# HGRN2 recurrence in a two-layer encoder: the masked scores of both directions summed on GpSimd before the product with the values

## The chip, the cores and the metric

One Trainium2 chip, one core. The metric is the device time of the whole kernel in microseconds (us), the median of several runs.

## The reference, cut to what matters

The program is a two-layer encoder on 512 tokens of width 1024. Layer 0 has a SwiGLU block, a neighbourhood attention and a second SwiGLU block; layer 1 has the same with an HGRN2 mixer in the middle. Only the mixer's recurrence is touched here. For each of 8 heads of width 128 it runs a chunked linear recurrence forwards and backwards over the tokens, in 8 chunks of 64 tokens:

```
def _gla_chunked(q, k, v, g):
    ...
    a = jnp.einsum('nbhtd,nbhsd->nbhts', q * jnp.exp(b - b_ref), k * jnp.exp(b_ref - b))
    a = jnp.where(tri, a, 0.0)
    o_intra = jnp.einsum('nbhts,nbhsv->nbhtv', a, v)
    ...
    _, o_inter = lax.scan(step, state0, (q_dec, k_dec, v, decay))
    return (o_intra + o_inter)...

    o_f = _gla_chunked(q, k_f, v, g_f)
    o_b = jnp.flip(_gla_chunked(jnp.flip(q, 1), jnp.flip(k_b, 1), jnp.flip(v, 1), jnp.flip(g_b, 1)), 1)
    o = o_f + o_b
    o = o * lax.rsqrt(jnp.mean(jnp.square(o), axis=-1, keepdims=True) + LN_EPS)
```

Both directions use the same values `v`, so the two products of masked scores and values, which are added in `o`, equal one product of the summed scores with the values.

## The kernel before

All matmuls of the large projections split their float32 operands in a high and a low part and run three products (lines 1383 to 1385). The program is a list of phases; the mixer is one phase (kind "hg") with one iteration for each of 8 heads, and in it TensorE runs five projection units for head i (`proj`, 24 matmuls of 512 columns each) and behind each unit one part of the recurrence of head i-1 (`hgrn`, line 1570). The order on every engine is written out by hand, and the engines meet by semaphores.

For head j and direction d the recurrence goes so:

- Part d (0 and 1): TensorE computes the scores of direction d into PSUM (line 1589), then turns the keys (line 1599).
- VectorE's `masked` (line 975) copies the scores inside the triangle to the tile `am[d]` in SBUF with one predicated copy (line 982); the rest of the tile was zeroed once. It waits for the scores (`a_mm`) and, before the tile may be written again, for the reads of the head before (`inter_mm`, line 980).
- Parts 1 and 2: TensorE computes the products of keys and values for each chunk (line 1611), and VectorE's `states` chains them to seven states for each direction (lines 994 and 997). `states` of direction 0 comes right after `masked` and `forget` of direction 1 (lines 942 and 947) in VectorE's order, `decay` (lines 954 to 973) stands around it, and the conversions of weights to their low parts (line 771) lie between.
- Part 3: TensorE multiplies the values by token `v_tok` with `am[0]` and then with `am[1]`, four blocks of 128 tokens each (line 1622), then adds states times decayed queries for seven chunks of each direction (line 1630), all in one PSUM bank; `inter_mm` rises once for each direction.
- Part 4: the mean square (line 1635), on which ScalarE and VectorE make the normed output.

GpSimd's queue in this phase is `gates` (line 1315), once for each head: the gated query (line 1318), the gated output gate (line 1322), and the decayed queries of both directions (line 1331), each behind its waits. SyncE issues the loads of the weights, one for each unit, when the slot is free.

After the last iteration the recurrence of head 7 is interleaved with the first products of the output projection (`out_part`, lines 1758 to 1771).

In the trace each float32 matmul without the split stands as two records, so the eight matmuls of line 1622 in one head are 16 records. Tile names in the rows are those of the memory: `h` is `v_tok` (and in other rows the normed output `on`), `sq` and `mean` are `qg[0]` and `qg[1]`, `zt` and `lg` are the keys, `e` is the tile `e1`.

Of the kernel before, what the change touches and what calls it, by code (L numbers as in the profile page):

```python
# [36 lines left out]
P = 128  # L37
ALU = mybir.AluOpType
# [7 lines left out]
T = 512  # L46
# [41 lines left out]
class Semaphores:  # L88

    def __init__(self, sem):  # L90
# [91 lines left out]
        self.qg_done = sem("qg_done")  # L182
        self.a_mm = sem("a_mm")
        self.am_ready = sem("am_ready")
        self.kkt_mm = sem("kkt_mm")
        self.kkt_ready = sem("kkt_ready")
        self.pp_mm = sem("pp_mm")
# [64 lines left out]
def build(nc, x_in, c_in, ada_w, ada_b, ln_g, ln_b, ffn_w_in, ffn_w_out, na_w_qkv, na_rpb, na_w_out,  # L252
# [3 lines left out]
    with ctx:  # L256
        def sb(name, shape, dt=F32, where=ctx):
            return where.enter_context(nc.sbuf_tensor(name, shape, dt))
# [36 lines left out]
        reg = ExitStack()  # L295
# [4 lines left out]
        reg = ExitStack()  # L300
# [8 lines left out]
        reg = ExitStack()  # L309
# [17 lines left out]
        reg = ExitStack()  # L327
        with reg:
            ohg_hi = sb("ohg_hi", [P, KT, T], F32R, where=reg)
            ohg_lo = sb("ohg_lo", [P, KT, T], F32R, where=reg)  # L330
            raw.append(sb("raw4", [P, KT, P], where=reg))
            w_hi.append(sb("w_hi4", [P, KT, P], F32R, where=reg))
            w_lo.append(sb("w_lo4", [P, KT, P], F32R, where=reg))
            q_raw = sb("q_raw", [P, T], where=reg)
            q_sig = sb("q_sig", [P, T], where=reg)
            v_raw = sb("v_raw", [P, T], where=reg)
            f_sig = [sb(f"f_sig{d}", [P, T], where=reg) for d in range(2)]
            gt_raw = sb("gt_raw", [P, T], where=reg)
            gt_sig = sb("gt_sig", [P, T], where=reg)
            gt = sb("gt", [P, T], where=reg)  # L340
            osq = sb("osq", [P, T], where=reg)
            hold = sb("hold", [P, 2], where=reg)
            kk = [zt[0], zt[1]]
            lg = [sb(f"lg{d}", [P, T], where=reg) for d in range(2)]
            cum = [sb(f"cum{d}", [P, T], where=reg) for d in range(2)]
            e1 = [sb(f"e1_{d}", [P, T], where=reg) for d in range(2)]
            am = [sb(f"am{d}", [P, T], where=reg) for d in range(2)]
            st = [sb(f"st{d}", [P, NCH - 1, P], where=reg) for d in range(2)]
            gam = [sb(f"gam{d}", [P, NCH], where=reg) for d in range(2)]
            gam_t = [sb(f"gam_t{d}", [P, NCH], where=reg) for d in range(2)]  # L350
            keep = [sb(f"keep{d}", [P, T], BF16, where=reg) for d in range(2)]
            tri = [sb(f"tri{d}", [P, P], U8, where=reg) for d in range(2)]
            tri_f = sb("tri_f", [P, P], where=reg)
            v_tok = h32[0]
            on = h32[1]
            kk_tok = [zsum, qsum]
            qg = [sq, mean]
            kk_early = [lg[0], lg[1]]

            def half_of(tile, d):  # L360
                return tile[:].rearrange("p (c t) -> p c t", t=CH)[:, :, d * (CH // 2):(d + 1) * (CH // 2)]
# [12 lines left out]
        ps = ctx.enter_context(nc.psum_tensor("ps", [P, 8, 512], F32))  # L374

        S = Semaphores(lambda name: ctx.enter_context(nc.semaphore(name)))
# [383 lines left out]
        def _(dve):  # L760
# [214 lines left out]
            def masked(j, d):  # L975
                n = j * 2 + d
                dve.wait_ge(S.am_zero, 3)
                dve.wait_ge(S.a_mm, n + 1)
                if not (isinstance(j, int) and j == 0):
                    dve.wait_ge(S.inter_mm, j * 2)  # L980
                nc.vector.memset(hold[:, d:d + 1], 0.0)
                nc.vector.copy_predicated(am[d][:].rearrange("p (a b) -> p a b", b=P),
                                          tri[d][:].rearrange("p (a b) -> p a b", a=1).to_broadcast([P, T // P, P]),
                                          ps[:, product_bank(j, d), :].rearrange("p (a b) -> p a b", b=P)).then_inc(S.am_ready, 1)
# [225 lines left out]
        def _(pool):  # L1210
# [73 lines left out]
            def hgrn_constants():  # L1284
# [27 lines left out]
                    pool.wait_ge(S.hconst, done)  # L1312
                nc.gpsimd.memset(tri_f[:, 0:1], 0.0).then_inc(S.am_zero, 1)

            def gates(i):
                later = not (isinstance(i, int) and i == 0)
                pool.wait_ge(S.ev_done, i * 5 + 4)
                nc.gpsimd.tensor_tensor(q_raw[:], q_raw[:], q_sig[:], ALU.mult).then_inc(S.qs_done, 1)
                pool.wait_ge(S.ev_done, i * 5 + 5)
                if later:  # L1320
                    pool.wait_ge(S.n2_done, i)
                nc.gpsimd.tensor_tensor(gt[:], gt_raw[:], gt_sig[:], ALU.mult).then_inc(S.gs_done, 1)
                for d in range(2):
                    n = i * 2 + d
                    lo = 1 - d
                    pool.wait_ge(S.qq_done, n + 1)
                    pool.wait_ge(S.gam_done, n + 1)
                    if later:
                        pool.wait_ge(S.inter_mm, n - 1)
                    part = lambda a: a.rearrange("p (c t) -> p c t", t=CH)[:, lo:lo + NCH - 1]  # L1330
                    nc.gpsimd.tensor_tensor(part(qg[d][:]), part(e1[d][:]),
                                            gam[d][:, lo:lo + NCH - 1].rearrange("p (a b) -> p a b", b=1).to_broadcast([P, NCH - 1, CH]),
                                            ALU.mult).then_inc(S.qg_done, 1)

            first = True
            for ph in phases:
                if ph.kind == "na":
                    pool.wait_ge(S.unit_done, ph.u0)
                    make_mask()
                    make_bias(0)  # L1340
                    with pool.Fori(1, ph.iters) as i:
                        make_bias(i)
                if ph.kind == "hg":
                    pool.wait_ge(S.unit_done, ph.u0)
                    hgrn_constants()
                    gates(0)
                    with pool.Fori(1, ph.iters) as i:
                        gates(i)
                if ph.kind == "out" and ph.last:
                    if first:  # L1350
                        restart_sums(0)
                        nc.gpsimd.memset(sq[:], 0.0).then_inc(S.qsum_done, 2)
                        nc.gpsimd.memset(zsum[:], 0.0).then_inc(S.zsum_done, 2)
                        pool.wait_ge(S.zsum_done, 2)
                        first = False
                    else:
                        restart_sums(ph.ln)
                    tiles = ph.body // ph.per_tile
                    with pool.Fori(0, ph.iters - 1) as i:
                        for j in range(tiles):  # L1360
                            add_up(ph, i, j, tiles)
                    for j in range(tiles - 1):
                        add_up(ph, ph.iters - 1, j, tiles)
                    if ph.ln < NLN - 1:
                        centre(ph)
                        next_residual(ph.ln)
                    else:
                        last_gains()
# [4 lines left out]
        def _(pe):  # L1373
# [196 lines left out]
            def hgrn(j, part):  # L1570
                first = isinstance(j, int) and j == 0
                if part in (0, 1):
                    d = part
                    n = j * 2 + d
# [22 lines left out]
                    for b in range(T // P):  # L1597
                        c = slice(b * P, (b + 1) * P)
# [15 lines left out]
                if part == 3:  # L1614
                    if not first:
                        pe.wait_ge(S.n1_done, j)
                    for d in range(2):
                        n = j * 2 + d
                        pe.wait_ge(S.am_ready, n + 1)
                        for b in range(T // P):  # L1620
                            c = slice(b * P, (b + 1) * P)
                            nc.tensor.matmul(ps[:, 7, c], v_tok[:, c], am[d][:, c], start=d == 0 and b == 0, stop=False,  # L1622
                                             skip_group_check=True)
                    for d in range(2):
                        n = j * 2 + d
                        pe.wait_ge(S.qg_done, n + 1)
                        order = list(range(NCH))[::1 - 2 * d]
                        for m, ch in enumerate(order[1:]):
                            pe.wait_ge(S.st_done, n * (NCH - 1) + m + 1)
                            ins = nc.tensor.matmul(ps[:, 7, ch * CH:(ch + 1) * CH], st[d][:, m], qg[d][:, ch * CH:(ch + 1) * CH],  # L1630
                                                   start=False, stop=d == 1 and m == NCH - 2, skip_group_check=True)
                        ins.then_inc(S.inter_mm, 1)
# [166 lines left out]
```

## Time and profile before

| what | value |
|---|---|
| median of 3 runs | 2214.96 us (2214.01 to 2216.57) |
| time of the profiled execution | 2215.02 us |
| its span, first to last instruction | 2213.3 us |
| TensorE busy | 2142.6 us, 97% of the span |
| VectorE busy | 1206.1 us, 54% |
| ScalarE busy | 811.8 us, 37% |
| GpSimd busy | 234.6 us, 11% |
| mean granted TensorE clock | 0.987 of full speed |

Times in the views are counted from the span's start. A row of the timeline merges neighbouring records of the same line: it gives the start of the first, the time to the end of the last, and their number; what stands in brackets is the idle time of the engine before it and the instruction that ended it. Ends of matmuls are modelled and overlap the next start, so the pace of TensorE is read from starts. PE is TensorE, DVE is VectorE, ACT is ScalarE, POOL is GpSimd.

### The profile page before, as it was taken

The numbers are of one execution on the slowest core, as the hardware profiler recorded it, in microseconds if no ns is written. First come the engines' busy times: TensorE is split into PE (matmuls) and PEld (weight loads), VectorE is DVE, ScalarE is ACT, GpSimd is POOL, SyncE is SP. The second block draws the span as 40 slices with busy tenths as digits, with TensorE's granted clock in tenths as the row PEclk, the third lists the DMA queues.
The fourth block names the chain that finished last, engine by engine and source line by source line (L and its number), as shares of the span: only waits on it lengthen the run. The fifth ranks groups of instructions, "written<-read, shape, count | busy, mean of one in ns | idle before, by whom it ended". The sixth has DMA issues, their size and how long they took to land.

```text
span 2213.3 us, 30410 instructions
## 1 busy us (share of the span) xinstructions
PE 2142.6 (97%) x10505; PEld 1781.8 (81%) x10505; DVE 1206.1 (54%) x1868; ACT 811.8 (37%) x1104; POOL 234.6 (11%) x230
## 2 busy tenths in 40 slices
PE   2999999999998999999999999999999999999998
PEld 2888888878887888888888888878888878888876
DVE  5656565555557656654633533567667555333334
ACT  3332222364535321222532222376666535322222
POOL 0000000241203000001300000141111122000002
PEclk7999999999999999999999999999999999999999
DMA  7666662333324757643334632332222123323321
GB/s 279 209 183 182 189 187 82 106 98 86 95 87 131 218 169 216 196 145 90 96 95 123 180 95 79 92 114 68 61 68 66 43 64 89 90 85 109 100 80 68
DMA packets 403012, 266.33 MB, mean 120 GB/s; under 512 B 9320, under 2 KB 361992, under 8 KB 402952
## 3 DMA queue, kind: packets, MB, share of 16 engines
q1 hardware_dynamic: 402952, 265.57, 40.2%
q8 instruction: 33, 0.54, 0.1%
q14 instruction: 27, 0.22, 0.0%
HBM read 263.37 MB, written 2.19 MB: 120 GB/s over the span
## 4 chain that ended last, share of the span: by engine, by line
PE 90%; DVE 3%; ACT 2%; issue 2%; DMA 1%; POOL 1%; SPq 1%; POOLq 0%; DVEq 0%; ACTq 0%
PE ps L1383 25%; PE ps L1385 25%; PE ps L1384 25%; PE ps L1398 1%; PE ps L1399 1%; PE ps L1589 1%; PE ps L1496 1%; PE ps L1630 1%; PE ps L1404 1%; PE ps L1423 1%; PE ps L1611 1%; PE ps L1558 1%; PE ps L1622 1%; PE ps L1543 1%; ACT w_hi L562 1%
## 5 line engine op out<-in xcount | busy, mean ns | idle before, releaser
L771 DVE TENSOR_TENSOR w_lo<-raw,w_hi 128x1024 fp32r<-128x1024 f32 (+2 forms) x384 | 435.7, 1136 | 779.6 <-ACT w_hi L562 779.1
L562 ACT ACTIVATE w_hi<-raw 128x1024 fp32r<-128x1024 f32 (+2 forms) x384 | 371.7, 969 | 1162.9 <-PE ps L1385 1094.6
L1383 PE MATMUL ps<-h_hi,w_hi 128*128 128x512 f32 x1744 | 689.0, 395 | 1.9 <-ACT q_sig L635 1.4
L1385 PE MATMUL ps<-h_hi,w_lo 128*128 128x512 f32 x1744 | 679.6, 390 | 0.0
L1384 PE MATMUL ps<-h_lo,w_hi 128*128 128x512 f32 x1744 | 678.7, 389 | 0.0
L1383 PEld LDWEIGHTS ps<-h_hi,w_hi 128*128 128x128 f32 x1744 | 327.5, 188 | 74.0 <-issue 3.1
L1385 PEld LDWEIGHTS ps<-h_hi,w_lo 128*128 128x128 f32 x1744 | 327.4, 188 | 69.5
L1384 PEld LDWEIGHTS ps<-h_lo,w_hi 128*128 128x128 f32 x1744 | 327.7, 188 | 67.3 <-issue 1.4
L1383 PE MATMUL ps<-g_hi,w_hi 128*128 128x512 f32 x704 | 276.5, 393 | 3.0 <-DVE x L803 3.0
L1385 PE MATMUL ps<-g_hi,w_lo 128*128 128x512 f32 x704 | 274.6, 390 | 0.0
L1384 PE MATMUL ps<-g_lo,w_hi 128*128 128x512 f32 x704 | 274.4, 390 | 0.0
L1249 POOL TENSOR_TENSOR zsum<-zsum,x 128x512 f32<-128x512 f32 x42 | 58.6, 1394 | 1470.2 <-DVE x L803 1469.6
L1383 PEld LDWEIGHTS ps<-g_hi,w_hi 128*128 128x128 f32 x704 | 132.6, 188 | 30.3 <-DVE w_lo L771 3.4
L1385 PEld LDWEIGHTS ps<-g_hi,w_lo 128*128 128x128 f32 x704 | 132.4, 188 | 28.2
L1384 PEld LDWEIGHTS ps<-g_lo,w_hi 128*128 128x128 f32 x704 | 132.7, 188 | 27.1
L1023 DVE SCALAR_TENSOR_TENSOR acc<-ada_raw,c_silu,acc 128x512 f32<-128x512 f32 x192 | 143.7, 749 | 4.9
L1398 PE MATMUL ps<-h_hi,w_hi 128*128 128x512 f32 x176 | 72.4, 411 | 7.3 <-DVE w_lo L771 5.0
L1399 PE MATMUL ps<-h_hi,w_lo 128*128 128x512 f32 x176 | 70.9, 403 | 0.0
L575 ACT ACTIVATE sq<-x 128x512 f32 (+1 forms) x48 | 30.3, 632 | 104.5 <-DVE x L803 84.3
L780 DVE TENSOR_TENSOR g<-s_tmp,ps 128x512 f32<-128x512 f32 x88 | 60.0, 682 | 12.7 <-ACT s_tmp L569 12.7
L784 DVE TENSOR_TENSOR g_lo<-g,g_hi 128x512 f32 (+1 forms) x88 | 60.9, 692 | 9.4
L831 DVE TENSOR_TENSOR qsum<-qsum,sq 128x512 f32<-128x512 f32 x42 | 44.5, 1060 | 27.1 <-ACT sq L575 27.1
(233 smaller groups left out, 2037.3 us busy)
## 6 DMA issues: line engine op xcount, KB each, us to landing
raw<-in_ffn_w_in_dram SPq DMA_DIRECT2D x176, 512.0 KB, 3.8
ada_raw<-in_ada_w_dram SPq DMA_DIRECT2D x128, 512.0 KB, 4.5
raw<-in_ffn_w_out_dram SPq DMA_DIRECT2D x64, 384.0 KB, 3.4
raw<-in_ffn_w_out_dram SPq DMA_DIRECT2D x64, 320.0 KB, 3.1
raw<-in_hgrn_w_in_dram SPq DMA_DIRECT2D x40, 512.0 KB, 3.7
raw<-in_na_w_qkv_dram SPq DMA_DIRECT2D x24, 512.0 KB, 3.6
boot<-in_ada_w_dram SPq DMA_DIRECT2D x16, 512.0 KB, 8.5
tab<-bias_rows SPq DMA_DIRECT2D x16, 256.0 KB, 3.7
```

The source lines that it names most:

```text
L562: nc.scalar.activation(w_hi[s][:, 0:ph.kt, :], raw[s][:, 0:ph.kt, :], ACT.Copy).then_inc(S.w_hi_done, 1)
L771: nc.vector.tensor_tensor(w_lo[s][:, 0:ph.kt, :], raw[s][:, 0:ph.kt, :], w_hi[s][:, 0:ph.kt, :].bitcast(F32), ALU.subtract).then_inc(S.w_l ...
L780: nc.vector.tensor_tensor(g32[par][:], s_tmp[par][:], ps[:, s, :], ALU.mult).then_inc(S.pair_free, 1)
L784: nc.vector.tensor_tensor(g_lo[:, bass.ds(i * 2 + par, 1)], g32[par][:], g_hi[:, bass.ds(i * 2 + par, 1)].bitcast(F32), ALU.subtract).then ...
L831: nc.vector.tensor_tensor(qsum[:], qsum[:], sq[:], ALU.add).then_inc(S.qsum_done, 1)
L1023: nc.vector.scalar_tensor_tensor(out=acc[:, 0:width], in0=w, scalar=c_silu[:, k:k + 1], in1=acc[:, 0:width], op0=ALU.mult, op1=ALU.add).th ...
L1249: nc.gpsimd.tensor_tensor(zsum[:], zsum[:], x[:, bass.ds(tile, 1)], ALU.add).then_inc(S.zsum_done, 1)
L1383: nc.tensor.matmul(ps[:, bank, :], w_hi[s][:, k, :], a, start=start and k == 0, stop=False)
L1384: nc.tensor.matmul(ps[:, bank, :], w_hi[s][:, k, :], b, start=False, stop=False)
L1385: ins = nc.tensor.matmul(ps[:, bank, :], w_lo[s][:, k, :], a, start=False, stop=stop and k == ph.kt - 1)
L1398: nc.tensor.matmul(ps[:, bank, :], w_hi[s][:, at, :], h_hi[:, at, :], start=at == 0, stop=False)
L1399: nc.tensor.matmul(ps[:, bank, :], w_lo[s][:, at, :], h_hi[:, at, :], start=False, stop=False)
```

## The change

GpSimd gets a step `both_ways(j)`: it waits until both `am` tiles of head j are ready and until TensorE has read the sum of the head before, adds the two tiles into a new tile `am_both` (one tensor_tensor of 128x512 float32), and raises `am_summed`. It stands at the head of `gates(j+1)`, and after the loop for the last head; `gates(1)` is taken out of the loop. TensorE's part 3 waits for `am_summed` and runs four matmuls with `am_both` instead of eight. VectorE's `masked` waits for `am_summed` of the head before instead of `inter_mm`.

```diff
@@ Semaphores
+        self.am_summed = sem("am_summed")
@@ tiles of the mixer
             am = [sb(f"am{d}", [P, T], where=reg) for d in range(2)]
+            am_both = sb("am_both", [P, T], where=reg)
@@ VectorE, masked
                 if not (isinstance(j, int) and j == 0):
-                    dve.wait_ge(S.inter_mm, j * 2)
+                    dve.wait_ge(S.am_summed, j)
@@ GpSimd
+            def both_ways(j):
+                pool.wait_ge(S.am_ready, j * 2 + 2)
+                if not (isinstance(j, int) and j == 0):
+                    pool.wait_ge(S.inter_mm, j * 2)
+                nc.gpsimd.tensor_tensor(am_both[:], am[0][:], am[1][:], ALU.add).then_inc(S.am_summed, 1)
+
             def gates(i):
                 later = not (isinstance(i, int) and i == 0)
+                if later:
+                    both_ways(i - 1)
                 pool.wait_ge(S.ev_done, i * 5 + 4)
...
                     gates(0)
-                    with pool.Fori(1, ph.iters) as i:
+                    gates(1)
+                    with pool.Fori(2, ph.iters) as i:
                         gates(i)
+                    both_ways(ph.iters - 1)
@@ TensorE, hgrn, part 3
-                    for d in range(2):
-                        n = j * 2 + d
-                        pe.wait_ge(S.am_ready, n + 1)
-                        for b in range(T // P):
-                            c = slice(b * P, (b + 1) * P)
-                            nc.tensor.matmul(ps[:, 7, c], v_tok[:, c], am[d][:, c], start=d == 0 and b == 0, stop=False,
-                                             skip_group_check=True)
+                    pe.wait_ge(S.am_summed, j + 1)
+                    for b in range(T // P):
+                        c = slice(b * P, (b + 1) * P)
+                        nc.tensor.matmul(ps[:, 7, c], v_tok[:, c], am_both[:, c], start=b == 0, stop=False, skip_group_check=True)
```

## Rows read from the trace of the kernel before

**Rows 1.** The page, part 1: busy time of each engine over the span.
```profile
PE 2142.6 (97%) x10505; PEld 1781.8 (81%) x10505; DVE 1206.1 (54%) x1868; ACT 811.8 (37%) x1104; POOL 234.6 (11%) x230
```

**Rows 2.** Busy time by stage: the second and the last full head iteration.
```profile
core 0: us, PE busy (x) PEld busy (x) DVE busy (x) ACT busy (x) POOL busy (x), PEclk, DMA share, GB/s
...
1508.27:1548.74 40.47, 40.47 (x245) 34.46 (x244) 26.50 (x48) 24.95 (x33) 6.35 (x4) 1.00 0.23 66
...
1710.61:1751.10 40.49, 40.49 (x244) 34.48 (x244) 26.89 (x48) 24.94 (x33) 5.38 (x4) 1.00 0.18 52
```

**Rows 3.** Who TensorE waited for between 1460 and 1800: total, times, longest.
```profile
PE ps L1383 <- ACT q_sig L635: 1.4, 1, 1.4
PE ps L1611 <- DVE st L997: 0.5, 1, 0.5
PE ps L1383 <- DVE w_lo L771: 0.4, 1, 0.4
```

**Rows 4.** Timeline of TensorE, 1545 to 1570: start, duration, what.
```profile
1548.58 1.95 PE L1622 MATMUL ps<-am,h 128*128 128x128 f32 x16
1550.36 1.67 PE L1630 MATMUL ps<-sq,st 128*128 128x64 f32 x14
1551.87 1.73 PE L1630 MATMUL ps<-mean,st 128*128 128x64 f32 x14
...
1565.69 1.00 PE L1589 MATMUL ps<-e,zt 128*128 128x64 f32 x8
```

**Rows 5.** The same timeline cut at 1549.7: what is left of that block.
```profile
1549.47 1.06 PE L1622 MATMUL ps<-am,h 128*128 128x128 f32 x8
```

**Rows 6.** Timeline of VectorE in the same head, 1530 to 1550.
```profile
1535.32 0.73 DVE L982 COPY_PREDICATED am<-tri,ps 128x512 f32<-128x512 uint8 x1
...
1536.51 0.43 DVE L947 TENSOR_SCALAR zt<-f_sig 128x512 f32<-128x512 f32 x1
1536.85 0.28 DVE L994 COPY st<-ps 128x128 f32<-128x128 f32 x1
...
1543.11 1.23 DVE L771 TENSOR_TENSOR w_lo<-raw,w_hi 128x1024 fp32r<-128x1024 f32 x1 [1.52 <-ACT w_hi L562]
...
1546.39 0.28 DVE L994 COPY st<-ps 128x128 f32<-128x128 f32 x1
1546.72 2.27 DVE L997 SCALAR_TENSOR_TENSOR st<-st,gam,ps 128x128 f32<-128x128 f32 x6
```

**Rows 7.** Timeline of GpSimd, 1476 to 1575.
```profile
1484.31 1.91 POOL L1331 TENSOR_TENSOR mean<-e,gam 128x448 f32<-128x448 f32 x1
...
1531.16 1.91 POOL L1331 TENSOR_TENSOR mean<-e,gam 128x448 f32<-128x448 f32 x1
1552.30 1.67 POOL L1318 TENSOR_TENSOR q_raw<-q_raw,q_sig 128x512 f32<-128x512 f32 x1 [19.22 <-ACT q_sig L635]
```

**Rows 8.** Line 1249, GpSimd's addition of two tiles: ns least/median/most.
```profile
L1249 POOL TENSOR_TENSOR zsum<-zsum,x x42: 1277/1297/1691, 386.9 to 2189.2; 128x512 f32<-128x512 f32 x42
```

**Rows 9.** Timeline of VectorE, 1550 to 1570, beside GpSimd's instruction at 1552.30.
```profile
1551.73 0.29 DVE L929 COPY lg<-zt 128x256 f32<-128x256 f32 x1
...
1552.87 1.24 DVE L929 COPY lg<-zt 128x256 f32<-128x256 f32 x1
...
1554.31 1.22 DVE L935 TENSOR_TENSOR e<-q_raw,e 128x512 f32<-128x512 f32 x2
```

**Rows 10.** Timeline of the last head, 1764 to 1800, engines but TensorE.
```profile
1771.62 1.38 POOL L1331 TENSOR_TENSOR sq<-e,gam 128x448 f32<-128x448 f32 x1
1772.13 0.74 DVE L982 COPY_PREDICATED am<-tri,ps 128x512 f32<-128x512 uint8 x1
...
1775.23 0.73 DVE L982 COPY_PREDICATED am<-tri,ps 128x512 f32<-128x512 uint8 x1
...
1776.68 0.29 DVE L994 COPY st<-ps 128x128 f32<-128x128 f32 x1 [0.72 <-PE ps L1611]
...
1780.95 2.26 DVE L997 SCALAR_TENSOR_TENSOR st<-st,gam,ps 128x128 f32<-128x128 f32 x6
```

**Rows 11.** Timeline of TensorE in the last head, 1771 to 1800.
```profile
1779.42 1.16 PE L1611 MATMUL ps<-h,qsum 64*128 64x128 f32 x16 [0.51 <-DVE st L997]
1780.51 2.05 PE L1622 MATMUL ps<-am,h 128*128 128x128 f32 x16
1782.40 1.67 PE L1630 MATMUL ps<-sq,st 128*128 128x64 f32 x14
1783.91 1.73 PE L1630 MATMUL ps<-mean,st 128*128 128x64 f32 x14
```

## The prediction
> **What bounds the kernel now.** I began with the busy times of the whole span: TensorE is busy 97% of it, and GpSimd, which gets new work, 11% [rows 1]. A share over the whole span says nothing about one stage, so I next cut the recurrence into its head iterations, from the start of one block of score products to the next. TensorE is busy 40.47 us of 40.47 in the second head and 40.49 of 40.49 in the last full one, at the full granted clock; VectorE has 26 to 27 us, ScalarE 25, GpSimd 5 to 6, and the DMA engines are busy to a quarter at most [rows 2]. Third, the list of TensorE's waits over the phase: 2.3 us in all, and none on a score tile [rows 3]. So TensorE's instruction stream is the stage's length, and an instruction taken from it is worth its pace, unless a new wait takes its place. The timelines of the other engines must say whether one does.
>
> **What the change takes from TensorE.** In each head the block of line 1622 starts at 1548.58 with 16 records, and line 1630 starts at 1550.36: 1.78 us [rows 4]. The same timeline cut later shows that the last eight of them start at 1549.47 [rows 5], so the first eight take 0.89 us and the last eight 0.89 us, 0.111 us for one record. (The duration that a row gives for one record is a modelled end and overlaps the next; half of the block's 1.95 us, 0.98 us, is an upper bound for the saving.) Eight records go in each of 8 heads: 8 x 0.89 = 7.1 us. The last head's block is not slower in a way that matters: 1780.51 to 1782.40, 1.89 us, half of it 0.95 us [rows 11]; I keep 0.89. From below, the saving could be nothing only if TensorE would then stand still; those cases are worked out next.
>
> **What it adds to GpSimd.** One addition of two 128x512 float32 tiles for each head. GpSimd does the same elsewhere in 1.30 us, 1.28 to 1.69 [rows 8], and its longest instruction of about this size in the phase is 1.91 us [rows 7]; I take 1.3 us and keep 1.9 as the upper end. Its start: the second `am` tile is done at 1535.32 + 0.73 = 1536.05 [rows 6]. GpSimd's last piece of `gates` ended at 1531.16 + 1.91 = 1533.07, and its next one starts at 1552.30 after 19.22 us of idleness [rows 7], so the queue is free, and what stands behind the sum in the queue is not held up. The wait on TensorE's reads is for the head before and was met long ago. The sum is there between 1537.4 and 1538.0, and TensorE asks for it at 1548.58: 10.6 us of cover. If that cover were gone, each microsecond of lateness would cost eight.
>
> In the last head there is less. `am` is done at 1775.23 + 0.73 = 1775.96 [rows 10], the sum at 1777.3 to 1777.9, TensorE asks at 1780.51 [rows 11]: 2.6 us at the worst. Nothing lost.
>
> The wait of `masked` moves from TensorE's reads to GpSimd's sum of the head before, which comes earlier; it did not bind before, and does not now. The third tile and the second peeled `gates` cost no instruction that any engine waits for; no DMA is added, and SyncE's queue is not touched. I take nothing for both.
>
> **What the sum does to VectorE.** The row that matters: at 1551.73 a copy of 128x256 takes 0.29 us; the same copy at 1552.87, started while GpSimd's instruction of 1552.30 to 1553.97 runs, takes 1.24 us and ends 0.14 us after it [rows 7, 9]. So such a VectorE instruction stands until GpSimd's is over. The new sum starts at 1536.1 and meets line 947 (1536.51, 0.43 us), which would then end at about 1537.6 to 1538.2 instead of 1536.94: VectorE falls back 0.7 to 1.3 us in each head. The Trainium skill says the same as a rule against such a change: "SBUF — State Buffer", in the section on two separate sides, calls the pair of ports that VectorE and GpSimd share an exclusive lock, held for the whole instruction, so that the other engine blocks fully. Charged in full, 8 times the 1.3 us of the row above, it would make 10.4 us against the 7.1 us saved, and the sum 2218.3 us; charged by what the delay reaches, it stays at the forecast, and the case in which the cover runs out is the third rival.
>
> It reaches an idle time of 1.52 us before the conversion at 1543.11 [rows 6], in which VectorE waits for ScalarE. That absorbs the delay nearly or wholly. What is left would move the states of direction 1, whose seventh is done at 1546.72 + 2.27 = 1548.99 [rows 6]. TensorE reads them from 1551.87 on [rows 4], after the change from 1550.98 on, one each 0.22 us, the seventh at 1552.3: 3.3 us of cover. The keys and queries for the next scores are done at 1554.31 + 1.22 = 1555.53 [rows 9] and asked for at 1565.69 [rows 4], which is 10 us. So the stall costs nothing up to 1.5 + 3.3 = 4.8 us in a head.
>
> In the last head VectorE is on the path: TensorE waits for the states of direction 0 before 1779.42 [rows 11], and these start at 1776.68 [rows 10], while the new sum runs. From below nothing, from above the rest of the sum: 1777.9 - 1776.7 = 1.2 us, once. Which? Lines 994 and 997 read PSUM. So does line 982, and at 1772.13, in the middle of a GpSimd instruction of 1771.62 to 1773.00, it takes 0.74 us against 0.73 alone [rows 10]. I take nothing. The states of direction 1, done at 1783.21 [rows 10], are read from 1783.91 on [rows 11], after the change from 1783.0 on; the seventh is read at 1784.3. This holds, with 1.1 us to spare.
>
> **Sum.** 2215.02 - 7.1 = 2207.9 us for the profiled execution; it lies 0.06 us from the median of the runs, so the same number stands for the median. Behind the recurrence nothing is timed by a clock of its own: TensorE's output products, the conversions and the loads all follow from the units, and the rest of the kernel moves forward by the same 7.1 us.
>
> **Rivals.**
> 1. Part of it comes back in the last head: the states of direction 0 are stopped by the sum after all. For it: the overlap in time is real. Against it: the row of line 982. Price up to 1.2 us: 2209.1. Chance 0.10.
> 2. The gain is hidden: TensorE waits in part 3, for the sum or for a state, for most of what it saved. For it: the sum is new work in a chain from TensorE over VectorE and GpSimd back to it. Against it: 10.6 us and 3.3 us of cover. It would have to give back over 0.34 us in each head to bring the gain under 4.4 us; with all of it given back the time is 2215.0. Chance 0.05.
> 3. Slower: VectorE's stall in `forget` grows over its cover and moves the states of direction 1 past TensorE's line 1630. It decides from 4.8 us of stall in a head, and the end is later than before from 4.8 + 0.9 = 5.7 us. If the two engines stopped one another by turns and the sum were stretched to four times the 1.67 us of [rows 7], 6.7 us, the loss would be 8 x (6.7 - 5.7) = 8 us: 2223. Against it: no GpSimd instruction of the phase is over 1.91 us. Chance 0.03.
> 4. The change doesn't do what it says, because the removed products were hidden behind something else; rows 2 and 3 leave no room for it. Chance 0.01, 2215.0.
>
> **How the numbers follow.** The forecast, 0.81, gives 2207.9. Its low end: 0.98 us saved in each head, 7.8 us, and the least of the runs, 0.95 us under the median: 2206.2. The high end: rival 1 with 1.2 us, and the highest run, 1.6 us over the median: 2210.7. The measurement can tell about 0.2%, 4.4 us, from no change; faster by more than that is under 2210.5. The forecast and rival 1 lie there but for an odd set of runs, 0.89; rivals 2 and 4 and that odd set make 0.08; rival 3 makes 0.03.
>
> **What would show it.** Line 1622 with 64 records in place of 128, and 0.9 us from its start to that of line 1630; head iterations of 39.6 us with TensorE busy throughout and no new wait of line 1622 or 1630; an addition of 1.3 to 1.9 us on GpSimd behind the second `am` of each head; line 947 stretched from 0.43 to 1.1 us or more; a shorter idle time before the conversion that follows; lines 994 and 997 unchanged in the last head. I am wrong if head iterations shrink by less than 0.8 us, if TensorE shows waits on the sum or on `st`, or if the gain is there in the phase and missing at the end.

## The result and the profile after

| what | before | after |
|---|---|---|
| median of 6 runs each | 2214.75 us (2213.89 to 2217.09) | 2206.78 us (2203.90 to 2209.53) |
| span of the profiled execution | 2213.3 us | 2205.3 us |
| ratio, 95% interval | | 0.9964 [0.9954, 0.9974] |

The kernel is 8.0 us faster by these medians; the interval makes it 5.8 to 10.2 us. Two repeats gave 7.5 and 7.3 us (below). The forecast was 7.1 us.

By stage first: two head iterations of the changed kernel, cut as in [rows 2]. The columns are the stretch, its length, busy time and records of each engine, the granted clock, the DMA share and GB/s.

```profile
1508.24:1547.81 39.57, 39.57 (x236) 33.56 (x236) 27.48 (x48) 24.94 (x33) 7.87 (x5) 1.00 0.23 67
...
1705.70:1745.27 39.57, 39.57 (x235) 33.56 (x234) 27.86 (x48) 24.93 (x33) 6.90 (x5) 1.00 0.18 53
```

An iteration is 39.57 us where it was 40.47, TensorE is busy in all of it, and VectorE and GpSimd have about 1 and 1.5 us more. TensorE's waits over the phase are the three of [rows 3], none new:

```profile
PE ps L1395 <- ACT q_sig L637: 1.4, 1, 1.4
PE ps L1623 <- DVE st L999: 0.5, 1, 0.5
PE ps L1395 <- DVE w_lo L773: 0.4, 1, 0.4
```

TensorE's timeline in the same head as [rows 4]; line 1622 is now 1632, line 1630 is 1639:

```profile
1547.65 1.05 PE L1632 MATMUL ps<-am_both,h 128*128 128x128 f32 x8
1548.54 1.67 PE L1639 MATMUL ps<-sq,st 128*128 128x64 f32 x14
1550.05 1.73 PE L1639 MATMUL ps<-mean,st 128*128 128x64 f32 x14
```

Eight records, 0.89 us from start to start, as worked out. GpSimd and VectorE at the place of the sum, to be read against [rows 6]:

```profile
1535.20 1.49 POOL L1321 TENSOR_TENSOR am_both<-am 128x512 f32<-128x512 f32 x1 [3.06 <-DVE am L984]
1551.36 1.69 POOL L1328 TENSOR_TENSOR q_raw<-q_raw,q_sig 128x512 f32<-128x512 f32 x1 [14.67 <-ACT q_sig L637]
```

```profile
1534.39 0.73 DVE L984 COPY_PREDICATED am<-tri,ps 128x512 f32<-128x512 uint8 x1
...
1535.02 0.53 DVE L944 TENSOR_SCALAR f_sig<-f_sig,lb 128x512 f32<-128x512 f32 x1
1535.58 1.40 DVE L949 TENSOR_SCALAR zt<-f_sig 128x512 f32<-128x512 f32 x1
...
1542.18 1.23 DVE L773 TENSOR_TENSOR w_lo<-raw,w_hi 128x1024 fp32r<-128x1024 f32 x1 [0.56 <-ACT w_hi L564]
```

The sum starts 0.08 us behind the masked copy and is there 11 us before TensorE asks. Line 949 (947 before) is stretched from 0.43 to 1.40 us: the 0.97 us that VectorE loses are taken from its idle time before the next conversion, which shrinks from 1.52 to 0.56 us, and they go no further.

In the last head the sum and VectorE's states overlap in time, to be read against [rows 10]:

```profile
1769.73 1.27 POOL L1321 TENSOR_TENSOR am_both<-am 128x512 f32<-128x512 f32 x1 [2.14 <-DVE am L984]
1770.38 0.29 DVE L996 COPY st<-ps 128x128 f32<-128x128 f32 x1 [0.73 <-PE ps L1623]
```

**Where the rest of the 8.0 us comes from.** I compared the starts of the same instruction in the two traces. Up to the first block of the recurrence the changed kernel is 0.03 us ahead; from there to the last mean square (line 1635, now 1644), start to start, it takes 272.33 us in place of 279.50, 7.17 us less. The next two terms lie behind the recurrence: 1.57 us are lost between 1810 and 1820, and 2.35 us are won behind 2131. With 0.02 us in between that is 8.0. The windows show what differs in these two places. First after, then before:

```profile
1810.00:1820.00 10.00, 9.47 (x49) 7.73 (x47) 5.68 (x9) 3.43 (x5) 1.66 (x1) 0.83 0.55 159
...
2140.00:2150.00 10.00, 7.89 (x35) 6.28 (x34) 5.59 (x7) 3.37 (x5) 1.29 (x1) 1.00 0.68 196
2150.00:2160.00 10.00, 10.00 (x45) 8.26 (x45) 5.55 (x7) 3.40 (x6) 2.59 (x2) 1.00 0.47 136
```

```profile
1810.00:1820.00 10.00, 9.55 (x43) 7.57 (x41) 8.75 (x11) 5.75 (x8) 6.44 (x4) 1.00 0.27 74
...
2140.00:2150.00 10.00, 9.63 (x43) 7.65 (x41) 0.04 (x1) 0.74 (x1) 0.00 (x0) 1.00 0.92 227
2150.00:2160.00 10.00, 7.39 (x26) 6.01 (x27) 7.62 (x9) 3.99 (x6) 2.58 (x2) 0.83 0.48 142
```

The granted clock (the third column from the end, the clock that TensorE was given as a share of its full speed) is down for a part of 1810 to 1820 after and not before, and for a part of 2150 to 2160 before and not after. In both places TensorE had gaps just before or in the stretch. I call them the early and the late fall of the clock. Whether they belong to the change is what the repeats are for.

### The profile page after: what moved, and what is told of

Same layout as the page of the kernel before. It is cut to its first block, busy times and chain, and to the rows that moved or that the text cites. A ratio compares the mean times of both kernels' runs of the same rounds, so it can differ in the third digit from the quotient of the medians.

```text
span 2205.3 us, 30296 instructions
## 1 busy us (share of the span) xinstructions
PE 2135.1 (97%) x10441; PEld 1774.5 (80%) x10441; DVE 1212.9 (55%) x1868; ACT 811.5 (37%) x1104; POOL 246.4 (11%) x238
## 4 chain that ended last, share of the span: by engine, by line
PE 91%; DVE 3%; ACT 2%; issue 1%; DMA 1%; POOL 1%; SPq 1%; POOLq 0%; DVEq 0%; ACTq 0%
PE ps L1395 25%; PE ps L1397 25%; PE ps L1396 25%; PE ps L1410 2%; PE ps L1411 1%; PE ps L1601 1%; PE ps L1416 1%; PE ps L1508 1%; PE ps L1639 1%; PE ps L1435 1%; PE ps L1623 1%; PE ps L1544 1%; PE ps L1570 1%; ACT w_hi L564 1%; PE ps L1555 1%
```

## The experiments

Theory 1: the gain is TensorE's shorter stream, 0.11 us a record, and the sum is hidden. Rivals: the sum costs something that the shorter stream pays for; or the order on VectorE decides. For each kernel I also give the stretch from the first product of scores and values to the last mean square, start to start: 279.50 us before, 272.33 us after.

**The changed kernel again (e0_after_again, e8_after_third).** No edit.

> The changed kernel once more, as the reference of this group. If the gain is TensorE's shorter stream alone, the distance from the start of the recurrence to the first product of the output projection is again 7.2 us shorter than before, and the whole time is 2207 us, with single runs spread by 2 to 3 us because the granted clock falls for a few microseconds in different places behind the recurrence. If the extra 0.9 us of the profiled run (8.0 against 7.1) belongs to the change, it is there again at the same place.

> The changed kernel a third time, beside the variants of this group. The stretch from the first product of scores and values to the last mean square is 272.3 us again; what differs between its profiles lies behind the recurrence, where the granted clock falls in one, both or none of two places, 1.4 to 2.4 us each. Median 2206 to 2208 us.

Measured: 2206.70 us, ratio 0.9962 [0.9948, 0.9975], and 2207.21 us, 0.9964 [0.9950, 0.9977], against 2214.23 and 2214.50 us of before in their groups. The stretch is 272.32 and 272.35 us. Behind it both profiles show the fall at 1810 to 1820; the first also shows one at 2140 to 2150, the second, like the first profile of the changed kernel, does not. The three profiles of the changed kernel span 8.0, 6.0 and 8.8 us less than that of the kernel before. So the 7.2 us of the recurrence come out the same each time and are the change's; what lies behind it varies from run to run, and the extra 0.9 us of the first profile are not a fixed part of the gain. The early fall is in all three of these profiles, though, so that the change has no part in it isn't shown.

**The sum without its use (e1_sum_unused).** GpSimd adds, TensorE keeps eight products, `masked` waits for both readers.

```diff
-                    pe.wait_ge(S.am_summed, j + 1)
-                    ... four products with am_both
+                    ... the eight products with am[0] and am[1] of the kernel before
```

> GpSimd makes the sum as in the changed kernel, but nobody reads it: TensorE keeps its eight products. Theory 1 (the sum is hidden, the gain is TensorE's stream): the time of the kernel before, 2215 us within 1 us, while the subtraction behind the second masked copy is stretched from 0.43 to 1.4 us. Rival (VectorE's stall costs something that the shorter stream paid for): 8 to 10 us more, 2223 to 2225 us, or 1 to 2 us more if only the last head pays.

Measured: 2214.53 us, ratio 1.0002 [0.9993, 1.0011]; the stretch 279.48 us. Its VectorE row is the stretched one:

```profile
1535.77 1.40 DVE L949 TENSOR_SCALAR zt<-f_sig 128x512 f32<-128x512 f32 x1
```

The stall is there in full and costs nothing. The rival is out.

**Four products without a sum (e2_four_no_sum).** The product takes `am[0]`; `both_ways` is not called; `masked` waits for `inter_mm` as before. The backward scores inside the chunks are left out.

```diff
-                        nc.tensor.matmul(ps[:, 7, c], v_tok[:, c], am_both[:, c], ...)
+                        nc.tensor.matmul(ps[:, 7, c], v_tok[:, c], am[0][:, c], ...)
```

> TensorE multiplies the values with the forward scores alone (four products), and no sum is made: the backward scores inside the chunks are left out of the output. Theory 1: the same time as the changed kernel, 2207 us within 1 us. Rival (the sum costs something there): 1 to 3 us less than the changed kernel.

Measured: 2208.31 us (0.9965 [0.9952, 0.9979]), 1.6 us over the changed kernel of its group, where I had allowed 1.0; the single runs spread from 2206.2 to 2210.4 us, so this says little, and the stretch decides. It is 272.34 us, that of the changed kernel: the sum adds nothing to it. Both falls of the clock are in its profile. With e1 this splits the change: the shorter stream alone is the whole 7.2 us, the sum alone nothing.

**The sum on VectorE (e4_vector_sums).**

```diff
+                if d == 1:
+                    dve.wait_ge(S.am_ready, n + 1)
+                    nc.vector.tensor_tensor(am_both[:], am[0][:], am[1][:], ALU.add).then_inc(S.am_summed, 1)
```

> VectorE makes the sum right behind its second masked copy, 0.7 us, and GpSimd gets nothing. Theory 1 (any engine that is idle enough will do): 2207 us as in the changed kernel, within 1 us, with the subtraction behind it back at 0.43 us. Rival (VectorE's order is what matters, above all in the last head, where TensorE waits for its states): 0.5 to 1 us more in the last head, 2208 us.

Measured: 2207.86 us, 0.9970 [0.9958, 0.9983]; the stretch 272.34 us. VectorE in its last head:

```profile
1769.19 0.69 DVE L989 TENSOR_TENSOR am_both<-am 128x512 f32<-128x512 f32 x1
1769.88 0.29 DVE L999 COPY st<-ps 128x128 f32<-128x128 f32 x1
```

The states wait for TensorE's products in any case (in the changed kernel with 0.73 us of idle time before them), and the addition fills just that gap. Line 949 is back at 0.43 us. Either engine will do.

**No product at all (e3_no_product).** TensorE waits for the sum and goes on with the states; the part inside the chunks is left out.

> TensorE waits for the sum but makes no product of scores and values at all: the part inside the chunks is left out of the output. Theory 1 (each record is worth 0.11 us, all along): the stretch from the first of these blocks to the last mean square is again 0.89 us shorter for each of 8 heads, 7.1 us under the changed kernel, 2199.7 us in all, within 1.5 us. Rival (at this pace something else begins to bind, a state or a key that comes too late): less than 5 us, with new waits of TensorE on `st` or `am_both`.

Measured: 2200.41 us (0.9937 [0.9923, 0.9950]), 6.3 us under the changed kernel of the group before, where I had expected 7.1 and allowed 1.5, with the three known waits in the phase. From the first product of line 1630 to the last mean square, which leaves seven of these blocks in the stretch, before takes 277.72 us, the changed kernel 271.44, this one 265.13: 6.28 and 6.31 us, 0.90 for each of the seven blocks. The pace holds for the second half of the records as for the first.

**The sum four, ten and eight times (e5_sum_x4, e5_sum_x10, e5_sum_x8).** The addition is repeated into the same tile, each behind a wait on the one before.

```diff
+                for m in range(3):
+                    nc.gpsimd.tensor_tensor(am_both[:], am[0][:], am[1][:], ALU.add).then_inc(S.am_more, 1)
+                    pool.wait_ge(S.am_more, j * 3 + m + 1)
```

> GpSimd makes the sum four times in a row, 5.3 to 6 us in each head. Theory 1 (only what TensorE asks for counts): head iterations stay at 39.57 us, since the fourth sum ends at 1541 and TensorE asks at 1547.8; in the last head it ends 1 to 1.5 us after TensorE asks; 2208 us in all. Rival 3 of the prediction (VectorE is stopped for as long as GpSimd works, past its cover of 4.8 us): iterations longer by 0.5 to 1.2 us, 2211 to 2217 us.

Measured with four: 2208.29 us, 0.9971 [0.9960, 0.9982]; the stretch 273.29 us, 0.96 more than the changed kernel, of which TensorE's one new wait, in the last head, is 0.92 us. GpSimd, and VectorE beside it:

```profile
1535.34 4.30 POOL L1323 TENSOR_TENSOR am_both<-am 128x512 f32<-128x512 f32 x3 [3.05 <-DVE am L985]
1539.72 2.12 POOL L1325 TENSOR_TENSOR am_both<-am 128x512 f32<-128x512 f32 x1
```

```profile
1535.72 1.41 DVE L950 TENSOR_SCALAR zt<-f_sig 128x512 f32<-128x512 f32 x1
...
1539.54 1.22 DVE L957 TENSOR_TENSOR_SCAN cum<-keep,lg 128x512 f32<-128x512 bf16 x1
1540.80 1.59 DVE L963 TENSOR_TENSOR lg<-cum 128x512 f32<-128x512 f32 x1
```

Of 6.5 us in which GpSimd works, VectorE loses 1.9: line 950 and line 963 (0.69 us before) are stopped, the states between them are not, and the scan, which started first, holds GpSimd up instead (2.12 us for one addition). Rival 3 of the prediction needed VectorE to be stopped for all of that time.

> The sum ten times in a row, 13 to 15 us in each head, past the cover of 12.6 us. Theory 1: now TensorE waits for the sum in each head, 0.4 to 2.4 us in seven heads and 8.5 to 10.5 us in the last, 2218 to 2234 us in all, and slower than the kernel before. Rival (cover was mis-read and the wait is hidden by something else): head iterations still 39.57 us and only the last head longer, 2216 us.

Measured with ten: 2296.84 us, 1.0369 [1.0355, 1.0383], far over the 2218 to 2234 us of theory 1. TensorE's waits for the sum, one of them in the timeline, and the time around it:

```profile
PE ps L1636 <- POOL am_both L1325: 43.7, 8, 9.0
```

```profile
1513.14 2.07 PE L1636 MATMUL ps<-am_both,h 128*128 128x128 f32 x8 [4.50 <-POOL am_both L1325]
```

```profile
1505.00:1513.00 8.00, 3.64 (x17) 2.67 (x15) 7.83 (x9) 3.88 (x7) 7.69 (x5) 0.88 0.23 66
1513.00:1523.00 10.00, 9.86 (x43) 9.59 (x44) 6.96 (x13) 3.27 (x5) 1.61 (x2) 0.50 0.18 54
1523.00:1533.00 10.00, 10.00 (x40) 7.82 (x39) 1.23 (x1) 4.11 (x7) 0.00 (x0) 0.92 0.04 7
```

Two things were off in my estimate. Ten additions back to back last 17 us and not 13 to 15, because VectorE's instructions get in between (in the last head, where VectorE has little to do, nine take 12.0 us, and 15.6 beside the full stream of a head), so the waits are 4.5 to 5.2 us in seven heads and 9.0 in the last. And they are only half of the price: the span is 89.8 us longer than that of the changed kernel, the waits are 43.7. The eight records behind the wait take 2.07 us in place of 1.05, and the clock stands at half, its 1.2 GHz level, for the 10 us behind it.

> The sum eight times in a row, some 13.5 us in each head against a cover of 12.6 us. Theory A (a wait costs its own length and no more): TensorE waits 1 to 1.5 us in each of the first seven heads and 6 to 7 us in the last, 2220 to 2224 us in all, the granted clock stays at full speed in the head iterations. Theory B (a wait of TensorE of any length also brings the clock down to its half level, as behind the waits of 4.5 to 5.2 us in the variant with ten sums): about 5 us more in each head, 2250 us and more.

Measured with eight: 2252.15 us, 1.0157 [1.0143, 1.0171]. The waits are 1.5 us in two heads, 2.1 in five and 6.3 in the last, 19.7 in all, and the span is 45.3 us longer. Two heads that follow one another:

```profile
1551.05 1.13 PE L1636 MATMUL ps<-am_both,h 128*128 128x128 f32 x8 [1.49 <-POOL am_both L1325]
...
1592.99 2.05 PE L1636 MATMUL ps<-am_both,h 128*128 128x128 f32 x8 [2.11 <-POOL am_both L1325]
```

```profile
1549.00:1559.00 10.00, 8.51 (x59) 7.49 (x58) 9.65 (x19) 5.44 (x8) 3.32 (x2) 1.00 0.36 105
1592.00:1602.00 10.00, 9.01 (x42) 8.94 (x43) 9.35 (x19) 5.26 (x8) 2.24 (x2) 0.54 0.26 78
...
1680.00:1690.00 10.00, 7.89 (x52) 6.83 (x50) 9.69 (x15) 5.24 (x8) 6.13 (x4) 1.00 0.19 52
1690.00:1700.00 10.00, 10.00 (x49) 8.08 (x49) 6.37 (x10) 5.71 (x8) 1.42 (x1) 1.00 0.18 52
```

Neither of my two theories stands as written; that the time meets the number of the second, 2250 us and more, is luck. Of the two waits shown, that of 1.49 us leaves the clock at full speed and that of 2.11 us brings it down; the wait before the block at 1686.52, again 2.11 us long, leaves it up. Four of the eight waits bring it down, three of 2.1 us and the one of 6.3. From the block at 1592.99 to the next it takes 46.76 us, from that at 1686.52 to the next 41.93, and both times hold a wait of 2.1 us: the fall costs 4.8 us. The 45.3 us hold a fifth fall too, from 1856 to about 1870, behind the recurrence. What decides between two waits of the same length these runs don't show.

**The mean square in one pass (e6_square_r, e7_square_r_again).** The squared output and the matrix of 1/128 become tiles of rounded float32, so that TensorE takes one record of 512 columns in place of two for each head; the mean square is computed with less precision.

```diff
-            osq = sb("osq", [P, T], where=reg)
+            osq = sb("osq", [P, T], F32R, where=reg)
-        head_w = sb("head_w", [P, P])
+        head_w = sb("head_w", [P, P], F32R)
```

> The changed kernel, and the product for the mean square of each head with rounded float32 operands in one pass instead of two records of 512 columns (0.86 us in all). Theory 1 (the stage is TensorE's stream): 0.23 us in place of 0.86, 8 x 0.63 = 5.0 us less, 2202 us. Rival (it lies beside a wait for ScalarE's roots): nothing or less than 2 us in the seven heads.

> The single-pass mean square once more. If its stage is TensorE's stream up to the last head, the median lies 4.5 us under the changed kernel of this group, and the 2 us measured in the last group were the clock behind the recurrence; if not, it lies 2 us under it again.

Measured: 2204.78 us (0.9957 [0.9943, 0.9971]), and 2203.59 us (0.9946 [0.9932, 0.9960]) beside 2207.21 us of the changed kernel in the same group: 3.6 us less, under my 5.0 and between the 2 and 4.5 us of the second expectation. All five runs of e7 lie below all five of the changed kernel beside them. The stretch is 268.41 and 268.43 us, 3.9 less. An iteration is 38.92 us, 0.65 less than 39.57, which for seven heads would be 4.6; the rest is about the size of a new wait in the last head, on a masked copy:

```profile
1762.43 1.07 PE L1601 MATMUL ps<-e,zt 128*128 128x64 f32 x8 [0.63 <-DVE am L984]
```

```profile
1759.87 1.66 DVE L1012 TENSOR_TENSOR ohg_lo<-h,ohg_hi 128x512 fp32r<-128x512 f32 x1
1761.46 0.72 DVE L984 COPY_PREDICATED am<-tri,ps 128x512 f32<-128x512 uint8 x1
```

Line 1012 takes 0.69 us behind the last head, where GpSimd is idle, and 1.66 here, beside the gates. It takes 1.66 us in the changed kernel too (at 1764.24), where no such wait stands in the list. So there seems to be a place, next to the one that I had looked at, where a stall of VectorE, by the gates and not by the sum, reaches TensorE once TensorE gets there sooner. That the wait goes away without the stall no run shows.

## Why the prediction was right, and where it was not

- **What bounds the stage.** This held: an iteration is TensorE's stream before and after, and e3 shows it for as many records again.
- **The saving.** 0.89 us for each of 8 heads was the term, 7.1 us; the stretch gives 7.17 us. In the last head it is 0.90: its eight records take 0.99 us (1774.21 to 1775.20), the sixteen of before 1.89.
- **GpSimd's sum.** I took 1.3 us; it is 1.49 in most heads, where its start overlaps line 944 on VectorE, and 1.27 in the last, where line 944 does not run. That the overlap is the reason is read from the rows and not tested. Inside the bound of 1.9, and hidden.
- **VectorE's stall.** Forecast 0.7 to 1.3 us, measured 0.97; absorbed by the idle time that I had named. The rule of the Trainium skill in "SBUF — State Buffer", on two separate sides, that the shared pair of ports is locked for a whole instruction, is what the rows of e5_sum_x4 show in both directions: line 963 stretched past the end of the addition (1540.80 to 1542.39 us, the addition to 1541.84), and an addition stretched to 2.12 us by the scan. The trace agrees with it for these instructions, and a charge of the full stall to the kernel's time would have missed by 10 us, as e1 shows.
- **The last head.** Line 996 runs wholly beside GpSimd's sum (1770.38 to 1770.67 us, the sum to 1771.00) and takes 0.29 us, as without it. Line 999 takes 2.26 us for six, of which only the first meets the sum. TensorE's wait for these states is 0.5 us as before, so rival 1 is out.
- **What moved behind the recurrence.** This step failed: that the rest of the kernel simply moves forward by 7.1 us. Nine profiles have no chain of eight or ten sums and the mean square as it was. In them the time from the last mean square to the first SiLU (ScalarE's activation in the SwiGLU block that follows) is 63.8 us without the early fall and 65.2 to 65.4 with it; that from the last SiLU to the end is 73.7 to 74.2 without the late fall and 75.7 to 76.5 with it. Before and e1 have only the late fall, and so have e4 and e5_sum_x4, whose recurrence is shorter; e2 and e3 have both. All three profiles of the changed kernel have the early one, and one of them the late one too. So the early fall may in part be a price of the change, but e4 runs the same TensorE stream without it, and what tips it stays open.
- **The range.** It held the median, but its ends took the scatter of three runs of before, 2.6 us; the six runs of the changed kernel spread over 5.6 us, and one of them, 2203.9 us, lies 2.3 us under the low end. The stretch bears out the term of 7.1 us. That the median of the whole kernel came as near to it is in part luck: the spans of the three profiles are 6.0 to 8.8 us shorter than that of before, by the falls behind the recurrence.

Records of 64 and of 128 moving columns run at the same pace here (28 in 3.07 us, 0.110, and 8 in 0.89, 0.111), all with a stationary operand of 128 partitions and 128 columns, so between these two widths the moving side does not set it. The Trainium skill, "TensorE: Matmul & The Clock Gate", on loading the stationary operand, gives the time of a load by its columns alone, columns divided by 1.2; worked out from that, an estimate for 128 columns is 107 ns. For these two blocks the trace agrees to 4 ns. It does not for the products of keys and values, whose stationary operand has 128 columns too but 64 partitions: 16 records in 1.09 us, 0.068 each [rows 11]. There the measurement decides, and what sets that pace no run here shows.

## What to carry to other kernels

- Where TensorE has no idle time in a stage, every record that another engine's idle time can save is worth its pace, and the pace is read from start to start, not from the durations of single records.
- A stall that GpSimd gives VectorE is real and often free: follow VectorE's order to the next idle time before charging it. A stall may begin to cost once TensorE comes sooner, as in e6, so look again after each step.
- A new wait of TensorE can be dearer than its length. With eight sums three of five waits of 2.1 us were followed by a fall of the clock that cost about 5 us more (46.76 against 41.93 us to the next block). So check in full that the new work is done before TensorE asks for it.

## What the runs showed of the hardware that was not expected

- Waits of 4.5 to 5.2 us on TensorE, once in each head of 50 us, were each accompanied by a fall of the granted clock from 2.4 to 1.2 GHz, and the time lost beyond the waits was as much again (89.8 - 43.7 = 46.1 us); of five waits of 2.1 us three did and two did not.
- A chain of GpSimd additions beside a busy VectorE runs at 1.7 us for each (nine in 15.6 us at 1545.83 with ten sums), against 1.3 us where VectorE has little to do (nine in 12.0 us at 1843.46).
